# Moving three modulation turns, a Fourier-stage product and the out-projection's order, and a new opening, in a two-layer hybrid transformer step

## The chip, the cores and the metric

The kernel runs on one core of one Trainium2 chip. The metric is the device time of one execution in microseconds (us), lower is better. Engines are named as in the profile: PE (TensorE, matrix products and transposes), DVE (VectorE), ACT (ScalarE), POOL (GpSimd), SP (SyncE, which issues most transfers).

## What is computed

One step of a small diffusion backbone: 128 context tokens and 512 latent tokens (640 in all), width 1024, two layers. Cut to what matters here:

```python
mod = silu(c) @ w_mod[layer] + b_mod[layer]          # two conditioning vectors, 6 x 1024 columns
sh1, sc1, g1, sh2, sc2, g2 = split(mod, 6)
h = rms_norm(x, norm1_w) * (1 + sc1) + sh1
q, k, v, rq, rk, rv, gf, gb, fx = split(h @ w_in)    # 2304 columns
attn = grouped_query_attention(rope(norm(q)), rope(norm(k)), v)
ret  = silu(gf) * norm(retention_fwd(rq, rk, rv)) + silu(gb) * norm(retention_bwd(rq, rk, rv))
four = real(fft2(fx))                                # over positions and 64 channels
x = x + g1 * (concat(attn, ret, four) @ w_out)
h2 = rms_norm(x, norm2_w) * (1 + sc2) + sh2
x = x + g2 * conv_ffn(h2)
```

## The kernel before

Everything runs in float32. Each large product is made of three: operands are split into a leading part and a rest (`w_hi`, `w_lo`, `act_hi`, `act_lo`), and hi*hi, hi*lo and lo*hi are added in PSUM. ACT makes the leading part, DVE the rest. Activations lie with the 1024 features on the partitions in eight blocks k (`x[:, k, :]`, 640 tokens), weights come in units of 256 columns, each split in two halves.

Every engine has its program written out by hand, and engines meet only at counting semaphores. So the order of work on an engine is the order of the code, and an instruction that waits holds back all that is written behind it on its engine. In the input projection the program walks over units u (`U_Q0` ... `U_DFT`), two jobs t each; j = 2u + t numbers the jobs. For `U_RK`, `U_RV` and `U_FX` job 0 is a `token_job` of four 128-token tiles and job 1 the fifth tile. Small work is put between: `mod_tiles` (products of the conditioning vectors with the modulation matrix), `mod_turned(L, r)` (two transposes that turn the r-th 1024 modulation values, copied to `mod_rows` by ACT, back to the partitions), `spread_q`, `keys_turned`, `at_product`.

The small results on PE share one PSUM place called C. The table `C_USE` fixes the order in which it is used in a layer: `take("C", ...)` waits on `c_free` until the reader of the use before has finished, `give` tells the reader. The reader of a turn is `gains(r)` on DVE, the reader of `rkt0` a DVE copy into `rkT`, the reader of `at00` and `at01` is `masked` on DVE. A job's PSUM pair is given back by `a_free` (t = 0) and `b_free` (t = 1).

The opening loads constants, the token rows (two loads under one semaphore), then four blocks b of the first modulation columns (`m_first`, 2 MB each, two loads each; only two blocks fit, so block b waits until block b - 2 has been used). PE transposes all rows, feature block by feature block, then makes the products of block b (`first_products(b)`); ACT copies them to `hf` (`first_rows_out`), PE turns them (`first_turn(b)`), DVE adds the bias (`first_bias`), and only then can ACT and DVE make the operands of feature blocks 2b and 2b + 1 (`first_lead`, `first_rest`) for the first unit, which PE works off feature block by feature block (`first_unit`).

The out projection's first unit (`U_OUT`) goes over eight feature blocks of the mixed heads: blocks 0 to 3 are attention (`o_ok`), 4 and 5 retention (`ret_sum`), 6 and 7 Fourier (`four_lo`, made by `rest_of_four` on DVE). `mixed_in(k)` holds the waits; `totals(3)` are the last softmax sums.

Of the kernel before, what the change touches and what calls it, by code (L numbers as in the profile page):

```python
# [20 lines left out]
P = 128  # L21
D = 1024
KD = D // P
# [60 lines left out]
def uses(*names):  # L84
# [4 lines left out]
C_USE = uses("qbc0", "qbc1", "qbc2", "mod0", "qbc3", "kbc", "vt", "sctx", "rkt0", "mod1", "rkt1",  # L89
             "pk0", "pk1", "tcx", "ocx", "at00", "mod2", "at01", "pk2", "pk3", "four0", "four1", "mod3", "pk4", "pk5", "pk6",  # L90
# [10 lines left out]
def program(nc, x_prompt, x_sample, c, cache_k, cache_v, state_ret, c_ctx, w_mod, b_mod, norm1_w, w_in,  # L101
# [9 lines left out]
    with ExitStack() as ctx:  # L111
# [178 lines left out]
        row_in = sem("row_in")  # L290
# [270 lines left out]
        def _(pe):  # L561
# [28 lines left out]
            def first_params(late):  # L590
                if not late:
                    pe.wait_ge(loads, 16)
# [45 lines left out]
            first_params(False)  # L638
            pe.wait_ge(row_in, 32)
            for k in range(KD):  # L640
                if k >= 2:
                    pe.wait_ge(xt_free[k % 2], k // 2)
                for t in range(NT):
                    ins = pe.transpose(pair[k % 2][:, P * t:P * t + P], rows[:, t, P * k:P * k + P], ident)
                ins.then_inc(xt_ps, 1)
            first_params(True)
            pe.wait_ge(silu_ok, 1)
            first_products(0)
# [3 lines left out]
            ins.then_inc(first_bc, 1)  # L652
            first_turn(0)
            first_products(1)
            first_turn(1)
# [153 lines left out]
            for i in range(2):  # L809
                pe.wait_ge(xt_free[i], 4)  # L810
            first_unit(0, blocks_between)

            for L in range(DEPTH):
# [141 lines left out]

                def beside_fx(i):
                    if i == 1:
                        keys_turned(1)
                    elif i >= 2:
                        early_peak(i - 2)  # L960

                def beside(u):
                    more = {U_RK: beside_rk, U_FX: beside_fx}.get(u)
# [8 lines left out]
                for u in range(U_GF):  # L972
                    for t in range(2):
# [16 lines left out]
                        if j == 14:  # L990
                            mod_turned(L, 2)

# [4 lines left out]
                        if j == 6:  # L997
                            mod_turned(L, 0)
# [266 lines left out]
                order = (4, 5, 6, 7, 0, 1, 2, 3)  # L1265
# [172 lines left out]
        def _(act):  # L1438
# [32 lines left out]
            def first_copy(k):  # L1471

                act.wait_ge(xt_ps, k + 1)
                act.activation(x[:, k, :], pair[1][:, 0:TOK], ACT.Copy).then_inc(xt_free[1], 1)

            def first_square(t):

                ins = act.activation(m_next[:, t % 4, :], rows[:, t, :], ACT.Square, accum_out=rstd[:, NT + t:NT + t + 1])
# [22 lines left out]
            act.sem_inc(sq_ok, KD)  # L1501
            act.wait_ge(prm_ok, 1)
            act.activation(silu_c[:, :, 0:2].rearrange("p k s -> p s k"),
                           prm[:, R_CC:R_N1].rearrange("p (s k) -> p s k", s=2), ACT.Silu).then_inc(silu_ok, 1)
            act.wait_ge(row_in, 32)
            first_square(0)
            first_square(1)
            for i in range(3):
                first_copy(2 * i + 1)
                first_square(2 + i)  # L1510
            first_copy(7)
            split_first(0)
            first_rows_out(0)
            first_lead(0)
            first_rows_out(1)
            first_lead(1)
            first_lead(2)
            first_rows_out(2)
            first_lead(3)
# [345 lines left out]
        def _(dve):  # L1865
# [81 lines left out]
            dve.memset(silu_c[:, :, :], 0.0)  # L1947
            params_out(False)
            for k in range(0, KD, 2):
                dve.wait_ge(xt_ps, k + 1)  # L1950
                tell(dve.tensor_copy(x[:, k, :], pair[0][:, 0:TOK]), xt_free[0])
# [7 lines left out]
            dve.wait_ge(xt_free[1], 4)  # L1959
            for k in range(4):  # L1960
                first_normed(k)
            first_bias(0)
            split(0, 0)
            for k in range(4, KD):
                first_normed(k)
            first_rest(0)
            first_bias(1)
            first_rest(1)
            first_rest(2)
            first_bias(2)  # L1970
            first_rest(3)
# [5 lines left out]
            for L in range(DEPTH):  # L1977
# [57 lines left out]
                for u in range(U_GF):  # L2035
# [3 lines left out]
                    for t in range(2):  # L2039
                        j = 2 * u + t  # L2040
                        if u == U_DFT:
                            if t == 0:
                                gains(2)
                            else:
                                masked(0, 1)
# [10 lines left out]
                        if 2 <= j <= 6:  # L2056
                            powers(j - 2)
                        if 4 <= j <= 7:
                            dve.wait_ge(c_done, NC * L + C_USE[f"qbc{j - 4}"] + 1)
                            tell(dve.tensor_tensor(qT[:, j - 4, :], qT[:, j - 4, :], PC[:, 0:TOK], ALU.mult), c_free)  # L2060
                        if j == 6:
# [709 lines left out]
```

## Time and profile before

| what | value |
|---|---|
| time, median of 3 runs | 1726.54 us (1725.77 to 1729.07) |
| the profiled execution: its own time, its span | 1725.72 us, 1723.9 us |
| PE busy | 1665.4 us, 97% |
| DVE, ACT, POOL busy | 966.8, 584.8, 162.5 us |
| memory traffic | 98 GB/s over the span |

The span is what the profile's rows cover; 1.8 us of the execution's own time lie around it. PE is busy nearly all the time, so what counts is where it waits, and where it runs at the lower of its two clock levels (granted clock 0.50 of full, that is 1.2 instead of 2.4 GHz).

### The profile page before, as it was taken

How to read it: one execution, taken by the hardware profiler on the slowest of the kernel's cores; microseconds unless marked ns; L12 is line 12 of the kernel's file. 1: busy time of each engine (PE TensorE's matmuls, PEld its weight loads, DVE VectorE, ACT ScalarE, POOL GpSimd, SP SyncE). 2: the span in 40 equal slices, each digit the busy share in tenths (PEclk: the TensorE clock that was granted, in tenths of full speed). 3: DMA queues.
4: the chain of work that ended last, by engine and by line, in shares of the span. 5: the costliest groups of instructions: out<-in, count | busy, mean ns of one | idle time of the engine just before them, and what ended most of it. 6: DMA issues, size and time to landing. Idle time of an engine off the chain costs nothing.

```text
span 1723.9 us, 30642 instructions
## 1 busy us (share of the span) xinstructions
PE 1665.4 (97%) x11869; PEld 1523.0 (88%) x11869; DVE 966.8 (56%) x1450; ACT 584.8 (34%) x1054; POOL 162.5 (9%) x140
## 2 busy tenths in 40 slices
PE   5999999999999999999999989999999999999997
PEld 4888785499999999999988878747999999999997
DVE  4335547857654663466563354686676466436654
ACT  5413235526322331233262312453543233213332
POOL 2010016600000000000001000362000000000000
PEclk9999999999999999999999999999999999999999
DMA  9554501033234223222224643102222322222222
GB/s 319 171 205 147 176 21 56 1 104 104 86 124 126 73 73 123 71 76 73 74 89 145 220 148 107 56 1 67 75 62 65 106 63 82 75 73 74 73 74 74
DMA packets 174340, 169.51 MB, mean 98 GB/s; under 512 B 10382, under 2 KB 160996, under 8 KB 173344
## 3 DMA queue, kind: packets, MB, share of 16 engines
q1 hardware_dynamic: 171456, 159.49, 29.3%
q0 software_dynamic: 2784, 8.65, 1.4%
q8 instruction: 68, 1.11, 0.3%
q14 instruction: 32, 0.26, 0.0%
HBM read 159.71 MB, written 8.39 MB: 98 GB/s over the span
## 4 chain that ended last, share of the span: by engine, by line
PE 83%; DVE 9%; ACT 4%; issue 2%; SPq 1%; DMA 1%; DVEq 0%; POOLq 0%; POOL 0%; ACTq 0%
PE psum L564 83%; DVE mx L2189 1%; ACT w_hi L1451 1%; DMA m_first<-in_w_mod_dram 1%; ACT hf L1750 1%; DVE r_bc L2206 1%; DVE w_lo L1878 0%; DVE nbx L2201 0%; SPq L458 0%; SPq L451 0%; ACT x L1553 0%; DVE act_lo L2175 0%; DVE o_raw L2213 0%; ACT qe L1548 0%; DVE act_lo L2219 0%
## 5 line engine op out<-in xcount | busy, mean ns | idle before, releaser
L564 PE MATMUL psum<-act_hi,w_hi 128*128 128x320 f32 x2048 | 499.1, 313 | 9.2 <-DVE act_lo L2224 4.2
L564 PE MATMUL psum<-act_hi,w_lo 128*128 128x320 f32 x2048 | 490.2, 309 | 0.0
L564 PE MATMUL psum<-act_lo,w_hi 128*128 128x320 f32 x2048 | 489.6, 309 | 0.0
L564 PEld LDWEIGHTS psum<-act_hi,w_hi 128*128 128x128 f32 x2048 | 347.0, 188 | 23.3 <-issue 15.8
L564 PEld LDWEIGHTS psum<-act_lo,w_hi 128*128 128x128 f32 x2048 | 348.4, 188 | 0.0
L564 PEld LDWEIGHTS psum<-act_hi,w_lo 128*128 128x128 f32 x2048 | 348.0, 188 | 0.0
L1878 DVE TENSOR_TENSOR w_lo<-w_stage,w_hi 128x1024 fp32r<-128x1024 f32 x192 | 227.4, 1222 | 36.2 <-ACT w_hi L1451 29.3
L1451 ACT ACTIVATE w_hi<-w_stage 128x1024 fp32r<-128x1024 f32 x186 | 187.1, 1048 | 156.3 <-PE psum L564 133.7
L564 PE MATMUL psum<-g_hi,w_hi 128*128 128x320 f32 x704 | 171.3, 310 | 0.0
L564 PE MATMUL psum<-g_lo,w_hi 128*128 128x320 f32 x704 | 170.6, 309 | 0.0
L564 PE MATMUL psum<-g_hi,w_lo 128*128 128x320 f32 x704 | 170.6, 309 | 0.0
L2512 DVE TENSOR_SCALAR cv<-u_sb,conv_l 128x641 f32<-128x641 f32 x88 | 54.0, 613 | 160.5 <-ACTq L1803 160.2
L2679 POOL TENSOR_TENSOR rstd<-vsum,half 128x10 f32<-128x10 f32 (+1 forms) x18 | 26.4, 1465 | 1143.8 <-DVEq L1872 1143.8
L564 PEld LDWEIGHTS psum<-g_hi,w_hi 128*128 128x128 f32 x704 | 120.1, 188 | 0.9 <-issue 0.8
L564 PEld LDWEIGHTS psum<-g_hi,w_lo 128*128 128x128 f32 x704 | 120.3, 188 | 0.0
L564 PEld LDWEIGHTS psum<-g_lo,w_hi 128*128 128x128 f32 x704 | 120.2, 188 | 0.0
L1799 ACT ACTIVATE u_sb<-psum 128x128 f32<-128x128 f32 x84 | 22.5, 268 | 248.6 <-PE psum L564 247.9
L2363 DVE SCALAR_TENSOR_TENSOR x<-psum,mod,x 128x128 f32 (+2 forms) x96 | 36.3, 433 | 100.7 <-PE psum L564 100.7
L2516 DVE SCALAR_TENSOR_TENSOR cv<-u_sb,conv_l,cv 128x641 f32<-128x641 f32 x88 | 78.1, 888 | 12.3 <-DVE cv L2514 8.3
L2514 DVE SCALAR_TENSOR_TENSOR cv<-u_sb,conv_l,cv 128x641 f32<-128x641 f32 x88 | 78.1, 887 | 12.1 <-DVE cv L2512 6.2
L2671 POOL TENSOR_TENSOR x<-x,pt 128x512 f32<-128x512 f32 x60 | 78.5, 1336 | 21.2 <-ACT pt L1655 21.2
L1809 ACT ACTIVATE g_hi<-gf 128x640 f32 (+1 forms) x44 | 32.5, 739 | 136.5 <-DVE gf L2520 136.5
(277 smaller groups left out, 1956.9 us busy)
## 6 DMA issues: line engine op xcount, KB each, us to landing
w_stage<-in_w_up_dram SPq DMA_DIRECT2D x176, 256.0 KB, 3.7
m_stage<-in_w_mod_dram SPq DMA_DIRECT2D x64, 512.0 KB, 4.5
w_stage<-in_w_down_dram SPq DMA_DIRECT2D x80, 256.0 KB, 3.3
w_stage<-in_w_in_dram SPq DMA_DIRECT2D x72, 256.0 KB, 5.5
m_first<-in_w_mod_dram SPq DMA_DIRECT2D x8, 1024.0 KB, 11.5
w_stage<-in_w_out_dram SPq DMA_DIRECT2D x32, 256.0 KB, 5.5
m_next<-in_w_mod_dram POOLq DMA_DIRECT2D x16, 512.0 KB, 5.2
x_keep<-x SPq DMA_DIRECT2D x2, 2560.0 KB, 11.8
```

Source lines behind the costliest of these rows:

```text
L564: return pe.matmul(out, lhs, rhs, start=start, stop=stop, skip_group_check=True)
L1451: act.activation(w_hi[:, u % 2, 1024 * h:1024 * h + 1024], w_stage[:, h, :], ACT.Copy).then_inc(w_hi_ok, 1)
L1750: ins = act.activation(hf[:, k % 3, lo:hi], tn[:, k % 3, lo:hi], ACT.Identity, bias=mod[:, shift + k, g:g + 1], scale=scale[:, k, g:g + 1])
L1799: act.activation(u_sb[:, t, 1:1 + CTX], psum[:, a, 0:CTX], ACT.Copy)
L1809: act.activation(g_hi[:, 2 * i + s, :], gf[:, :], ACT.Copy).then_inc(g_hi_ok, 1)
L1878: dve.tensor_tensor(w_lo[:, u % 2, cols], w_stage[:, h, :], w_hi[:, u % 2, cols].bitcast(F32), ALU.subtract).then_inc(w_split, 1)
L2363: ins = dve.scalar_tensor_tensor(x[:, m, lo:hi], src, mod[:, gains + m, g:g + 1], x[:, m, lo:hi], ALU.mult, ALU.add)
L2512: chain.link(dve.tensor_scalar(cv[:, t, c1], u_sb[:, t, c1], conv_l[:, 1, bass.ds(tile, 1)], conv_l[:, 3, bass.ds(tile, 1)], ALU.mult, ALU ...
L2514: chain.link(dve.scalar_tensor_tensor(cv[:, t, c1], u_sb[:, t, 0:1 + TOK], conv_l[:, 0, bass.ds(tile, 1)], cv[:, t, c1], ALU.mult, ALU.add))
L2516: tell(dve.scalar_tensor_tensor(cv[:, t, c1], u_sb[:, t, 2:3 + TOK], conv_l[:, 2, bass.ds(tile, 1)], cv[:, t, c1], ALU.mult, ALU.add), cv_ok)
L2671: pool.tensor_tensor(total, pt[:, e, 0, :] if t == 1 else total, pt[:, e, t % 3, :], ALU.add).then_inc(p_added, 1)
L2679: pool.tensor_tensor(dst, vsum[:, at % (2 * NT):at % (2 * NT) + w], half[:, 0:w], ALU.pow).then_inc(rs_ok, 1)
```

## The change

The turn of modulation values 0 goes from behind job 6 into the middle of job 7; turn 1 from behind job 11 (and behind `keys_turned(0)`) into job 10, ahead of its fourth tile; turn 2 from behind job 14 into the second Fourier job, ahead of its last four products, with `at_product(0, 1)` now ahead of it. `C_USE` and the places of `gains` on DVE follow. The out projection begins with the retention blocks and two attention blocks, and each block waits for its own operand only. In the opening the rows come in five loads with a semaphore each and are transposed tile by tile; PE spreads the norm ahead of the first products; the turn of block 1 and the products of blocks 2 and 3 move into the first unit.

```diff
-C_USE = uses("qbc0", "qbc1", "qbc2", "mod0", "qbc3", "kbc", "vt", "sctx", "rkt0", "mod1", "rkt1",
-             "pk0", "pk1", "tcx", "ocx", "at00", "mod2", "at01", "pk2", "pk3", "four0", "four1", "mod3", "pk4", "pk5", "pk6",
+C_USE = uses("qbc0", "qbc1", "qbc2", "mod0", "qbc3", "kbc", "vt", "sctx", "mod1", "rkt0", "rkt1",
+             "pk0", "pk1", "tcx", "ocx", "at00", "at01", "mod2", "pk2", "pk3", "four0", "four1", "mod3", "pk4", "pk5", "pk6",
...
-            sp.dma_start(rows[:, 0, :], x_prompt[0]).then_inc(row_in, 16)
-            sp.dma_start(rows[:, 1:NT, :], x_sample[0].rearrange("(t p) n -> p t n", p=P)).then_inc(row_in, 16)
+            sp.dma_start(rows[:, 0, :], x_prompt[0]).then_inc(row_in[0], 16)
+            for t in range(1, NT):
+                sp.dma_start(rows[:, t, :], x_sample[0, P * (t - 1):P * t, :]).then_inc(row_in[t], 16)
...
-                if k in (2, 4):
-                    first_products(k // 2 + 1)
-                    first_turn(k // 2 + 1)
+                if k in (1, 3, 4):
+                    first_turn({1: 1, 3: 2, 4: 3}[k])
+                if k in (1, 3):
+                    first_products(2 + k // 2)
...
+                        if m == 2 and t == 1:
+                            mod_turned(L, 2)
...
+                def beside_rv(i):
+                    if i == 3:
+                        mod_turned(L, 1)
...
-                            tile(u, t, between=(lambda: rotate(2 * u + t - 3)) if 3 <= 2 * u + t <= 6 else None)
+                            tile(u, t, between=(lambda: rotate(2 * u + t - 3)) if 3 <= 2 * u + t <= 6 else
+                                 (lambda: mod_turned(L, 0)) if 2 * u + t == 7 else None)
...
-                        if j == 14:
-                            mod_turned(L, 2)
-
...
-                        if j == 6:
-                            mod_turned(L, 0)
...
-                            mod_turned(L, 1)
...
-                    elif k == 4:
-                        split_wait(L, 2 * U_OUT + 2)
-                        pe.wait_ge(four_lo, 2 * L + 2)
-                        pe.wait_ge(ret_sum, 2 * L + 2)
-                        pe.wait_ge(oc_ok, L + 1)
-                    elif k == 6:
-                        totals(3)
+                    elif k < 6:
+                        if k == 4:
+                            split_wait(L, 2 * U_OUT + 2)
+                            pe.wait_ge(oc_ok, L + 1)
+                        pe.wait_ge(ret_sum, 2 * L + k - 3)
+                    else:
+                        pe.wait_ge(four_lo, 2 * L + k - 5)
+                        if k == 6:
+                            totals(3)
...
-                order = (4, 5, 6, 7, 0, 1, 2, 3)
+                order = (4, 5, 0, 1, 6, 7, 2, 3)
...
+                                if g == 0:
+                                    gains(1)
...
-                        if j == 11:
-                            gains(1)
```

How the instructions move, at three places. First PE's opening, from the products of block 0 on. `m_first,silu_c` are the products of a block, `const,hf` its turn, `const,rstd` the spread of the norm, the rest is the first unit. Before:

```order
L564 MATMUL psum<-m_first,silu_c 32x256 x16
L564 MATMUL psum<-const,rstd 128x128 x5
L564 MATMUL psum<-const,hf 128x2 x4
L564 MATMUL psum<-m_first,silu_c 32x256 x16
L564 MATMUL psum<-const,hf 128x2 x4
L564 MATMUL psum<-act_hi,w_hi 128x320 x2
```

And with the change, up to the products of block 2:

```order
L565 MATMUL psum<-const,rstd 128x128 x5
L565 MATMUL psum<-m_first,silu_c 32x256 x16
L565 MATMUL psum<-const,hf 128x2 x4
L565 MATMUL psum<-m_first,silu_c 32x256 x16
L565 MATMUL psum<-act_hi,w_hi 128x320 x2
L565 MATMUL psum<-act_lo,w_hi 128x320 x2
L565 MATMUL psum<-act_hi,w_lo 128x320 x2
L565 MATMUL psum<-act_hi,w_hi 128x320 x2
L565 MATMUL psum<-act_lo,w_hi 128x320 x2
L565 MATMUL psum<-act_hi,w_lo 128x320 x2
L565 MATMUL psum<-const,hf 128x2 x4
L565 MATMUL psum<-m_first,silu_c 32x256 x16
```

The spread comes ahead of block 0's products, and one feature block of the unit stands between block 1's products and their turn.

Second, PE behind the `rv` unit of a layer, with the semaphores waited for in brackets (`const,rk` is `keys_turned(0)`, `mod_rows` is turn 1, then comes the first tile of `fx`). Before:

```order
L564 MATMUL psum<-m_stage,silu_c 32x256 x3
L882 MATMUL psum<-const,rk 128x128 [waits c_free,tok_ok]
L882 MATMUL psum<-const,rk 128x128 x4
L612 MATMUL psum<-const,mod_rows 128x128 [waits c_free,m_rows_ok]
L612 MATMUL psum<-const,mod_rows 128x128
L564 MATMUL psum<-w_hi,act_hi 128x256 [waits w_split,a_free]
```

And with the change:

```order
L565 MATMUL psum<-m_stage,silu_c 32x256 x3
L886 MATMUL psum<-const,rk 128x128 [waits c_free,tok_ok]
L886 MATMUL psum<-const,rk 128x128 x4
L565 MATMUL psum<-w_hi,act_hi 128x256 [waits w_split,a_free]
L565 MATMUL psum<-w_hi,act_lo 128x256
```

The turn is gone from here; what is left ahead of the tile is its own wait for the PSUM pair.

Third, PE in the second Fourier job (`rqT,rkT` is `at_product(0, 1)`, the `fx` products are the Fourier job). Before:

```order
L612 MATMUL psum<-const,mod_rows 128x128 [waits c_free,m_rows_ok]
L612 MATMUL psum<-const,mod_rows 128x128
L564 MATMUL psum<-rqT,rkT 128x128 [waits c_free]
L564 MATMUL psum<-rqT,rkT 128x128 x4
L564 MATMUL psum<-w_hi,fx_hi 128x512 [waits b_free]
L564 MATMUL psum<-w_hi,fx_hi 128x512 x3
L564 MATMUL psum<-w_hi,fx_lo 128x512 x4
L564 MATMUL psum<-w_lo,fx_hi 128x512 x4
```

And with the change:

```order
L565 MATMUL psum<-rqT,rkT 128x128 [waits c_free]
L565 MATMUL psum<-rqT,rkT 128x128 x4
L565 MATMUL psum<-w_hi,fx_hi 128x512 [waits b_free]
L565 MATMUL psum<-w_hi,fx_hi 128x512 x3
L565 MATMUL psum<-w_hi,fx_lo 128x512 x4
L612 MATMUL psum<-const,mod_rows 128x128 [waits c_free,m_rows_ok]
L612 MATMUL psum<-const,mod_rows 128x128
L565 MATMUL psum<-w_lo,fx_hi 128x512 x4
```

The turn now waits for the reader of `at_product(0, 1)`, not the other way round.

## Rows read from the trace of the kernel before

**Rows 1.** The page, part 1: busy time, share of the span, instructions

```profile
PE 1665.4 (97%) x11869; PEld 1523.0 (88%) x11869; DVE 966.8 (56%) x1450; ACT 584.8 (34%) x1054; POOL 162.5 (9%) x140
```

**Rows 2.** PE's waits, whole span: total us, times, longest us

```profile
PE psum L612 <- DVE rkT L2110: 7.9, 2, 4.0
...
PE psum L564 <- DVE act_lo L2224: 4.2, 2, 2.1
PE psum L564 <- ACT hf L1489: 2.4, 4, 0.7
PE psum L612 <- DVEq L1872: 2.1, 2, 1.1
```

**Rows 3.** Timeline of PE, opening: start us, us, instruction, [idle before, releaser]

```profile
28.44 3.28 PE L564 MATMUL psum<-m_first,silu_c 128*32 128x256 f32 x32 [4.71 <-DMA m_first<-in_w_mod_dram]
32.44 1.05 PE L564 MATMUL psum<-const,hf 128*128 128x2 f32 x8 [0.73 <-ACT hf L1489]
...
37.11 1.93 PE L564 MATMUL psum<-m_first,silu_c 128*32 128x256 f32 x32
39.77 1.05 PE L564 MATMUL psum<-const,hf 128*128 128x2 f32 x8 [0.72 <-ACT hf L1489]
```

**Rows 4.** Timeline of DVE, opening

```profile
30.91 0.82 DVE L1945 TENSOR_TENSOR act_lo<-xn,act_hi 128x640 fp32r<-128x640 f32 x1
...
36.13 0.82 DVE L1945 TENSOR_TENSOR act_lo<-xn,act_hi 128x640 fp32r<-128x640 f32 x1 [1.03 <-ACT act_hi L1499]
```

**Rows 5.** DMA issues, 0 to 60 us: count, KB each, median us to landing

```profile
rows<-in_x_sample_dram SPq DMA_DIRECT2D x1, 2048.0 KB, 9.4
...
rows<-in_x_prompt_dram SPq DMA_DIRECT2D x1, 512.0 KB, 4.1
```

**Rows 6.** Busy time by window, us; PEclk is the granted clock

```profile
164.40:167.60 3.20, 3.20 (x16) 3.20 (x16) 2.54 (x3) 0.00 (x0) 0.00 (x0) 0.50 0.02 5
195.00:201.60 6.60, 6.60 (x20) 5.22 (x20) 1.87 (x5) 0.00 (x0) 0.00 (x0) 0.50 0.57 193
1034.80:1038.10 3.30, 3.30 (x10) 2.52 (x9) 1.23 (x2) 0.00 (x0) 0.00 (x0) 0.50 1.01 356
337.00:339.20 2.20, 0.07 (x3) 0.07 (x1) 2.20 (x3) 2.08 (x3) 1.12 (x1) 1.00 0.00 0
```

**Rows 7.** Timeline of PE, first layer, from `rv` to `fx`

```profile
159.52 0.77 PE L882 MATMUL psum<-const,rk 128*128 128x128 f32 x5
164.24 0.58 PE L612 MATMUL psum<-const,mod_rows 128*128 128x128 f32 x2 [3.95 <-DVE rkT L2110]
...
168.87 0.71 PE L882 MATMUL psum<-const,rk 128*128 128x128 f32 x5
...
172.38 0.85 PE L564 MATMUL psum<-m_stage,silu_c 128*32 128x256 f32 x12
```

**Rows 8.** Timeline of DVE, the same place

```profile
160.68 1.22 DVE L2104 SCALAR_TENSOR_TENSOR rv<-rv_sum,psum 128x1024 f32<-128x1024 f32 x1
162.14 0.43 DVE L2103 TENSOR_REDUCE rv_sum<-psum 128x4 f32<-128x256 f32 x1 [0.24 <-DVE rv L2104]
```

**Rows 9.** Timeline of PE, first layer, the two Fourier jobs

```profile
185.78 1.19 PE L564 MATMUL psum<-w_hi,fx_hi 128*128 128x512 f32 x4
...
189.25 1.07 PE L564 MATMUL psum<-w_lo,fx_hi 128*128 128x512 f32 x4
...
191.69 0.44 PE L612 MATMUL psum<-const,mod_rows 128*128 128x128 f32 x2
194.39 1.91 PE L564 MATMUL psum<-rqT,rkT 64*128 64x128 f32 x10 [2.25 <-DVEq L1872]
...
202.23 1.07 PE L564 MATMUL psum<-m_stage,silu_c 128*32 128x256 f32 x16
```

**Rows 10.** Timeline of DVE, the same place (`masked(0, 1)`)

```profile
196.34 1.56 DVE L2022 TENSOR_TENSOR x<-psum,const 128x640 f32<-128x640 f32 x2 [1.02 <-PE psum L564]
```

**Rows 11.** Timeline of DVE, out projection (`last_sum`)

```profile
341.00 1.28 DVE L2232 TENSOR_TENSOR x<-x,pt 128x512 f32<-128x512 f32 x2
```

More of the change, by code:

```diff
@@ L289, in program @@
         const_in = sem("const_in")
-        row_in = sem("row_in")
+        row_in = [sem(f"row_in{t}") for t in range(NT)]
         loads_late = sem("loads_late")
@@ L636, in first_turn @@
                 ins.then_inc(first_turned, 1)
[L638 to L644, printed above, removed]
+            pe.wait_ge(loads, 16)
+            for t in range(NT):
+                if t == 2:
+                    first_params(False)
+                pe.wait_ge(row_in[t], 16)
+                if t >= 2:
+                    pe.wait_ge(xt_free[t % 2], t // 2)
+                for k in range(KD):
+                    ins = pe.transpose(pair[t % 2][:, P * k:P * k + P], rows[:, t, P * k:P * k + P], ident)
                 ins.then_inc(xt_ps, 1)
             first_params(True)
-            pe.wait_ge(silu_ok, 1)
-            first_products(0)
             pe.wait_ge(first_rs, 1)
@@ L803, in blocks_between @@
             def blocks_between(k):
-                if k in (2, 4):
-                    first_products(k // 2 + 1)
-                    first_turn(k // 2 + 1)
-            for i in range(2):
-                pe.wait_ge(xt_free[i], 4)
+                if k in (1, 3, 4):
+                    first_turn({1: 1, 3: 2, 4: 3}[k])
+                if k in (1, 3):
+                    first_products(2 + k // 2)
+            pe.wait_ge(xt_free[0], 3)
+            pe.wait_ge(xt_free[1], 2)
             first_unit(0, blocks_between)
@@ L962, in beside @@
                 def beside(u):
-                    more = {U_RK: beside_rk, U_FX: beside_fx}.get(u)
+                    more = {U_RK: beside_rk, U_RV: beside_rv, U_FX: beside_fx}.get(u)
                     def between(i):
@@ L1468, in lead, with first_copy @@
                 ins.then_inc(told, 1)
-            def first_copy(k):
-                act.wait_ge(xt_ps, k + 1)
-                act.activation(x[:, k, :], pair[1][:, 0:TOK], ACT.Copy).then_inc(xt_free[1], 1)
+            def first_copy(t):
+                act.wait_ge(xt_ps, t + 1)
+                act.activation(x[:, :, P * t:P * t + P], pair[1].rearrange("p (k n) -> p k n", k=KD), ACT.Copy).then_inc(xt_free[1], 1)
             def first_square(t):
+                act.wait_ge(row_in[t], 16)
                 ins = act.activation(m_next[:, t % 4, :], rows[:, t, :], ACT.Square, accum_out=rstd[:, NT + t:NT + t + 1])
@@ L1504, in _ @@
                            prm[:, R_CC:R_N1].rearrange("p (s k) -> p s k", s=2), ACT.Silu).then_inc(silu_ok, 1)
[L1505 to L1511, printed above, removed]
+            first_square(3)
+            first_copy(3)
+            first_square(4)
+            first_rows_out(0)
             split_first(0)
-            first_rows_out(0)
             first_lead(0)
+            first_lead(1)
             first_rows_out(1)
-            first_lead(1)
             first_lead(2)
+            first_lead(3)
             first_rows_out(2)
-            first_lead(3)
             first_lead(4)
@@ L1947, in _, with first_copy @@
             dve.memset(silu_c[:, :, :], 0.0)
+            def first_copy(t):
+                dve.wait_ge(xt_ps, t + 1)
+                tell(dve.tensor_copy(x[:, :, P * t:P * t + P], pair[0].rearrange("p (k n) -> p k n", k=KD)), xt_free[0])
+            first_copy(0)
             params_out(False)
-            for k in range(0, KD, 2):
-                dve.wait_ge(xt_ps, k + 1)
-                tell(dve.tensor_copy(x[:, k, :], pair[0][:, 0:TOK]), xt_free[0])
+            first_copy(2)
+            first_copy(4)
             dve.wait_ge(first_ss, 1)
@@ L1958, in _ @@
             dve.wait_ge(first_bc, 1)
-            dve.wait_ge(xt_free[1], 4)
-            for k in range(4):
+            dve.wait_ge(xt_free[1], 2)
+            for k in range(6):
                 first_normed(k)
             first_bias(0)
-            split(0, 0)
-            for k in range(4, KD):
-                first_normed(k)
+            split_half(0, 0, 0)
             first_rest(0)
+            first_rest(1)
+            split_half(0, 0, 1)
+            first_normed(6)
+            first_normed(7)
             first_bias(1)
-            first_rest(1)
             first_rest(2)
+            first_rest(3)
             first_bias(2)
-            first_rest(3)
             first_rest(4)
@@ L2057, in _ @@
                             powers(j - 2)
+                        if j == 7:
+                            gains(0)
                         if 4 <= j <= 7:
```

15 lines of the change are left out of this document (8 added, 7 removed).

## The prediction

> **What bounds the kernel now.** I read the page's busy shares first: PE is busy 1665.4 of 1723.9 us [rows 1], so an edit can win only where PE stands still or runs at its lower level. Next the list of what PE waited for, over the whole span [rows 2]: it names the places that the change touches, each met once in a layer. Turn 1 waits 7.9 us in all for the DVE copy into `rkT`, turn 0 2.1 us, the out projection 4.2 us for `rest_of_four`, and the opening 2.4 us for ACT's copies into `hf`. Then the timelines at these places, because a wait in a sum does not say what is late next. Last the windows with the granted clock: behind the wait of turn 1 the level is 0.50 for 3.2 us, behind the wait in the Fourier stage for 6.6 us in the first layer and 3.3 us in the second [rows 6]. There 256-column products run at about half pace, so a wait costs more than its own length.
>
> **The change, part by part.** The sum is made against the profiled execution, 1725.72 us; the median of the runs lies 0.8 us above it.
>
> *Opening, 2.2 us.* PE stands 4.71 us until block 1 lands and starts its products at 28.44 [rows 3]. Nothing in front of that point can be won: all that the new row loads, the tile-wise transposes and the early spread give ends in a longer wait for the same block. The table load that ACT's square and SiLU now need between them, and the wider copies, are also in front of it, and are hidden as long as the first operands are ready when the products of block 1 end. They were ready at 30.91 + 0.82 = 31.73 before [rows 4], the products ended at 28.44 + 3.28 = 31.72 [rows 3], and now the work ahead of these operands starts sooner. Behind that point PE waited three times for a copy into `hf`, 0.73, 0.72 and, alike, 0.72 us ([rows 3], of the 2.4 in [rows 2]); now a feature block of the unit or the next block's products cover each copy. Is the cover long enough? From the start of turn 1 to the end of the rest of feature block 2 it was 36.13 + 0.82 - 32.44 = 4.5 us [rows 3, 4]. In the new order turn 1 (0.9), the products of block 2 (1.93) and feature block 1 stand between, a feature block being half of 37.11 - 32.44 - 0.9, so 1.9 [rows 3]: 4.7 in all. It fits by 0.2, and the later copies stand behind two feature blocks, so I take all 2.2 and keep 0.7 to 2.2 as bounds (one wait surviving twice over). Block 3's load still starts when block 1's products end, and its products come some 4 us sooner than before; that lies inside the bound.
>
> *Turn 0, 2.1 us.* PE waited 1.07 us in each layer for the reader of `qbc2` [rows 2]. Half a job later that reader is long done, and the turn's own time stays. `gains(0)` then runs half a job ahead of the spread that waits for it. No new wait.
>
> *Turn 1, 6.6 us.* Before, PE started `keys_turned(0)` at 159.52, waited 3.95 us in front of turn 1, ran a tile partly at the lower level and reached `keys_turned(1)` at 168.87 [rows 7]. With the turn gone, what is late next is the PSUM pair of that tile: DVE gives it back after the `rv` step, 160.68 + 1.22, and 0.24 on, at 162.14 [rows 8]. DVE now does `gains(1)` before it, which I put at 0.3 (0.17 is the shortest step of that kind, and each chained step adds 0.24 as in [rows 8]), so 162.45. A tile at the full level is 172.38 - 168.87 = 3.51 with the transposes in it, 3.1 without [rows 7]. So `keys_turned(1)` starts at 165.55: 3.3 us sooner, in two layers 6.6. About 1.8 us of idle stay. In its new place the turn waits for ACT's exponentials; `gains(1)` comes on DVE behind work that waits for the same exponentials, so PE is there first. Behind the turn on PE are two tiles; if it waited there, they and then DVE's `rv` step would be late, up to the 3.3.
>
> *Fourier stage, 5.8 us.* Before, turn 2 started at 191.69, `at_product(0, 1)` waited 2.25 us for its reader, and the next `mod_tiles` began at 202.23 [rows 9]. Now `at_product(0, 1)` starts at 191.69 without a wait, since its place is free once `masked(0, 0)` is done. It and the first eight products take what the same pieces take in job 0, 189.25 - 185.78 = 3.47 [rows 9]; turn 2 is reached at 195.16. It then waits for `masked(0, 1)`. On DVE this step could start at 196.34 - 1.02 = 195.32 [rows 10], less 0.3 for `gains(2)`, now behind it; plus 1.56 and 0.24 it is done at 196.85. So a wait of 1.7 us takes the place of 2.25. The turn (0.25) and the rest of the job (1.4, from 189.25 to the 1.0 us of `mod_tiles` ahead of 191.69) end at 198.5: 3.7 us sooner. In the second layer the low stretch was 3.3 us shorter [rows 6], worth 1.6, so 2.1 there. This stands on the clock staying up.
>
> *Out projection, 4.2 us.* The two waits of 2.1 us go [rows 2]: blocks 4, 5, 0 and 1 have had their operands for a while. What could be late next are the last sums, whose addends are ready at 341.00 + 1.28 = 342.3 [rows 11]. They now stand behind four feature blocks of 1.9, so at about 337 + 7.5 = 344.5: no wait. The step that follows them (DVE's last head) gets 1.6 us less time on the clock, but ahead of its user stand seven further parts of a unit. I cost that at nothing; up to 1 us per layer if DVE were later.
>
> Sum: 2.2 + 2.1 + 6.6 + 5.8 + 4.2 = 20.9, hence 1704.8; 1705 with a little of the median's distance.
>
> **The rivals.** *The clock falls at the two waits that stay* (1.8 and 1.7 us a layer). For it: a wait of 2.25 us was followed by the low level in both layers [rows 6, 9]. Against it: the 2.1 us ahead of the out projection were not; the window over that wait shows 1.00 [rows 6]. Price: 3.2 us at half level cost 1.6 behind turn 1, the Fourier stretches 3.3 and 1.6; with both places in both layers 1.6 + 1.6 + 3.3 + 1.6 = 8.1, so 1713; one place alone 1708 to 1710.
>
> *The turn-1 wait only changes its name.* If DVE reaches the `rv` step 3.3 us later (because `gains(1)` holds it up), the 6.6 are lost: 1711.5. Against it: PE passes the turn a tile and a half ahead of DVE.
>
> *The row loads make everything behind them late.* One row load of 512 KB took 4.1 us, the one of 2048 KB 9.4 [rows 5]. Were five taken in turn at 4.1, the rows would end at about 21.5 instead of 11, and block 1 would land up to 10 us later: 1715. Against it: the 2048 KB took 9.4 us, not four times 4.1 = 16.4, so a good part of the 4.1 is paid once and not for each 512 KB in a row. The Trainium skill ("DMA: Bandwidth & Descriptors", section "Bandwidth", its rule to batch transfers to at least 1 MiB for three quarters of the peak) speaks against this split. By an estimate from that page the 2.5 MB would end some 3 us later and the sum would be about 1708; the opening's block 1 in the changed trace decides.
>
> *Slower than before.* The wait now stands inside the Fourier job; if the level stayed at 0.50 through the gates behind it, each microsecond there costs half of one. To eat 20.9 and 3.4 (0.2%) more it needs 24 us at half level in each layer beyond what was lost before; the longest stretch seen is 6.6 us [rows 6]. With 30 us per layer it is 1731.
>
> **How the numbers follow.** Forecast as worked out 0.63, its own range 1702 to 1708 (DVE steps a few tenths shorter at the four remaining waits below, the opening's 0.7 and 1 us per layer in the out projection above). Clock falling 0.20; turn 1 unchanged 0.07; late rows 0.05; slower 0.03; others within 0.2% 0.02. The range 1702 to 1713 reaches to the clock case and takes in turn 1. A difference of 0.2% (3.4 us) is about what a measurement of this kernel can tell from none: faster 0.95, same 0.02, slower 0.03.
>
> **What would show it.** Right: PE's list has no wait for `hf`, for `rkT` or for `rest_of_four`; a wait of about 1.8 us in front of `fx`'s first tile in both layers, and one of about 1.7 us at turn 2, both followed by products at full pace; the first unit's last feature block ends about 2 us sooner after block 1's products. Wrong: windows at 0.50 behind these two waits, block 1's products starting later than 28.4, or a new wait in the `rv` unit or ahead of `U_OUT`'s last feature block.

## The result and the profile after

The changed kernel takes 1701.67 us (median; 1700.6 to 1704.11), the kernel before, run beside it, 1726.42 us: a ratio of 0.9856, 95% interval 0.9839 to 0.9873, so 24.75 us faster. The profiled execution has a time of its own of 1702.52 us and a span of 1700.7, 23.2 us less than the profiled execution of before in both. The forecast was 1705, its range 1702 to 1713: the time lies 0.3 us below the range.

The page's first part, against [rows 1]: PE is busy 5.8 us less, with as many products as before.

```profile
PE 1659.6 (98%) x11869; PEld 1520.2 (89%) x11869; DVE 966.5 (57%) x1449; ACT 586.8 (35%) x1053; POOL 162.8 (10%) x140
```

What PE waited for over the whole span, against [rows 2] (total us, times, longest):

```profile
PE psum L565 <- DVEq L1878: 6.2, 7, 2.1
...
PE psum L565 <- DVE mx L2200: 5.2, 11, 0.9
PE psum L565 <- DMA m_first<-in_w_mod_dram: 3.1, 1, 3.1
...
PE psum L612 <- DVEq L1878: 2.8, 2, 1.4
...
PE psum L565 <- ACT hf L1495: 0.7, 1, 0.7
```

The waits for `rkT` and for `rest_of_four` are gone, of four for `hf` one is left (block 0's, ahead of block 1's landing). The third row is that landing. L612 <- DVEq is now turn 2, and in the first row the two longest stand ahead of `fx`. Left out are, among others, the waits of the opening ahead of that landing (5.8 us for the first rows, 3.0 us for the norm).

PE in the opening, against [rows 3]. Block 1's products start 0.3 us sooner, at half pace for the most part as before, and the later turns and products follow without a wait:

```profile
24.00 1.05 PE L565 MATMUL psum<-const,hf 128*128 128x2 f32 x8 [0.73 <-ACT hf L1495]
28.14 3.64 PE L565 MATMUL psum<-m_first,silu_c 128*32 128x256 f32 x32 [3.08 <-DMA m_first<-in_w_mod_dram]
...
33.79 0.95 PE L565 MATMUL psum<-const,hf 128*128 128x2 f32 x8
34.67 1.93 PE L565 MATMUL psum<-m_first,silu_c 128*32 128x256 f32 x32
...
53.78 0.56 PE L565 MATMUL psum<-act_hi,w_hi 128*128 128x320 f32 x2 [0.72 <-ACTq L1577]
```

The last row begins the second unit. Before, it began 2.48 us later:

```profile
56.26 0.56 PE L564 MATMUL psum<-act_hi,w_hi 128*128 128x320 f32 x2 [0.72 <-ACTq L1571]
```

The rows, now in five loads, have all landed at 12.4 us (the last load is issued at 3.13 and takes 9.3), before at 11.1. Block 1 is not later for it.

PE from `rv` to `fx` in the first layer, against [rows 7]: the two products of `const,rk` are `keys_turned(0)` and `keys_turned(1)`, the row between is `fx`'s first product.

```profile
156.18 0.77 PE L886 MATMUL psum<-const,rk 128*128 128x128 f32 x5
158.99 0.39 PE L565 MATMUL psum<-w_hi,act_hi 128*128 128x256 f32 x1 [2.04 <-DVEq L1878]
161.97 0.71 PE L886 MATMUL psum<-const,rk 128*128 128x128 f32 x5
```

From the first to the last it takes 5.79 us (9.35 before). In the second layer the same wait is followed by products of 0.41 instead of 0.28 us, and `keys_turned(1)` comes 4.48 us behind `fx`'s first product, not 2.98:

```profile
987.92 0.58 PE L565 MATMUL psum<-w_hi,act_hi 128*128 128x256 f32 x1 [2.06 <-DVEq L1878]
988.29 0.41 PE L565 MATMUL psum<-w_hi,act_lo 128*128 128x256 f32 x1
...
992.40 0.71 PE L886 MATMUL psum<-const,rk 128*128 128x128 f32 x5
```

DVE at the same place in the first layer, against [rows 8]. The `rv` step ends at 157.56 + 1.22 = 158.78, and 0.2 later PE goes on:

```profile
155.97 0.43 DVE L2113 COPY rv_ctx<-psum 128x256 f32<-128x256 f32 x1
156.31 1.22 DVE L2116 TENSOR_REDUCE rv_sum<-psum 128x16 f32<-128x1024 f32 x1
157.56 1.22 DVE L2117 SCALAR_TENSOR_TENSOR rv<-rv_sum,psum 128x1024 f32<-128x1024 f32 x1
```

The second Fourier job, against [rows 9]: turn 2 in its new place, with the rest of the job and the next `mod_tiles` behind it at full pace.

```profile
189.65 0.41 PE L612 MATMUL psum<-const,mod_rows 128*128 128x128 f32 x2 [1.42 <-DVEq L1878]
189.81 1.17 PE L565 MATMUL psum<-w_lo,fx_hi 128*128 128x512 f32 x4
...
191.36 0.85 PE L565 MATMUL psum<-m_stage,silu_c 128*32 128x256 f32 x12
```

DVE there: the first of its four small copies and the step `masked(0, 1)`, which ends the wait at turn 2, and the first copy of before.

```profile
187.20 0.29 DVE L2059 COPY dft_y<-dft_y 128x255 f32<-128x255 f32 x1
...
187.80 1.55 DVE L2034 TENSOR_TENSOR x<-psum,const 128x640 f32<-128x640 f32 x2
```

```profile
194.42 0.30 DVE L2048 COPY dft_y<-dft_y 128x255 f32<-128x255 f32 x1
```

The out projection starts at 326.84 without a wait, and the last sums come up at 334.07 without one:

```profile
326.84 0.56 PE L565 MATMUL psum<-act_hi,w_hi 128*128 128x320 f32 x2
...
334.07 1.08 PE L565 MATMUL psum<-x,const 128*64 128x512 f32 x4
```

Windows of the changed kernel (busy time of PE, PEld, DVE, ACT, POOL; then the granted clock), as in [rows 6], followed by two of the kernel before in its softmax part, which the prediction did not look at:

```profile
159.00:162.40 3.40, 3.40 (x28) 3.40 (x29) 3.10 (x5) 0.00 (x0) 0.00 (x0) 1.00 0.33 127
189.60:193.00 3.40, 3.35 (x48) 2.51 (x50) 0.74 (x5) 1.22 (x5) 0.00 (x0) 1.00 0.73 249
257.30:260.70 3.40, 3.40 (x11) 2.15 (x11) 2.93 (x4) 2.35 (x4) 3.40 (x3) 0.53 0.00 0
...
987.90:991.30 3.40, 3.38 (x16) 3.39 (x17) 3.07 (x5) 0.00 (x0) 0.00 (x0) 0.50 0.32 130
```

```profile
1106.60:1110.00 3.40, 3.40 (x9) 1.27 (x8) 3.09 (x5) 1.96 (x4) 3.27 (x3) 0.52 0.00 0
1147.60:1151.00 3.40, 3.40 (x10) 0.76 (x8) 3.08 (x5) 0.00 (x0) 0.47 (x1) 0.53 0.00 0
```

A stretch at 0.50 is each time some 3.4 us long and loses 1.7 us of full clock. I call it a fall; one of 6.6 us, as in [rows 6], counts as two. Behind the opening, the profile before has seven falls, the profile after two. Left out of these counts, here and below, are the opening and the last 13 us, where every profile has one or two falls more.

Where the 23.2 us came from, by the start of the same instructions in both traces, step by step (first layer, then second): opening 2.48; turn 0 1.06 and 1.06; turn 1 3.35 and 1.82; Fourier 3.96 and 2.41; softmax part -0.79 (the fall at 257) and +1.10 and +1.61 (the falls at 1106 and 1147, gone); out projection 2.24 and 2.15; turn 3 0.28; the end 0.5. So a fall that comes or goes in the softmax part changes the time by 0.8 to 1.6 us.

### The profile page after: what moved, and what is told of

It reads as the page before. It is cut to its first block, busy times and chain, and to the rows that moved or that the text cites. A ratio compares the mean times of both kernels' runs of the same rounds, so it can differ in the third digit from the quotient of the medians.

```text
span 1700.7 us, 30647 instructions
## 1 busy us (share of the span) xinstructions
PE 1659.6 (98%) x11869; PEld 1520.2 (89%) x11869; DVE 966.5 (57%) x1449; ACT 586.8 (35%) x1053; POOL 162.8 (10%) x140
## 4 chain that ended last, share of the span: by engine, by line
PE 85%; DVE 8%; ACT 3%; issue 2%; SPq 1%; DMA 1%; DVEq 0%; POOLq 0%; POOL 0%; ACTq 0%
PE psum L565 84%; DVE mx L2200 1%; ACT w_hi L1456 1%; DMA m_first<-in_w_mod_dram 1%; ACT hf L1756 1%; DVE w_lo L1884 1%; SPq L459 0%; DVE nbx L2212 0%; DVE x L2034 0%; ACT x L1559 0%; DVE act_lo L2186 0%; SPq L452 0%; ACT qe L1554 0%; DVE mx L2040 0%; DVE kp L2105 0%
## 5 line engine op out<-in xcount | busy, mean ns | idle before, releaser
L565 PEld LDWEIGHTS psum<-act_hi,w_hi 128*128 128x128 f32 x2048 | 346.9, 188 | 20.9 <-issue 13.5
```

The costliest lines, as they stand in the source:

```text
L565: return pe.matmul(out, lhs, rhs, start=start, stop=stop, skip_group_check=True)
```

## The experiments

In the table the ratio is to the kernel before on the same chip, whose medians were 1727.38, 1726.42 and 1726.1 us for the three groups. The clock is the mean granted clock of a run, lowest and highest of the runs.

| kernel | us, median | ratio, 95% interval | clock |
|---|---|---|---|
| `only_opening` | 1721.15 | 0.9961, 0.9948 to 0.9974 | 0.987 to 0.990 |
| `only_turns` | 1718.02 | 0.9943, 0.9921 to 0.9966 | 0.989 to 0.995 |
| `only_fourier` | 1720.03 | 0.9954, 0.9935 to 0.9972 | 0.991 to 0.993 |
| `only_out` | 1722.04 | 0.9973, 0.9959 to 0.9987 | 0.987 to 0.992 |
| `before_again` (one run) | 1726.05 | | 0.989 |
| `after_again` | 1702.04 | 0.9850, 0.9832 to 0.9869 | 0.993 to 0.994 |
| `keys_later` | 1698.57 | 0.9829, 0.9814 to 0.9845 | 0.995 to 0.996 |
| `turn2_later` | 1701.92 | 0.9844, 0.9827 to 0.9861 | 0.990 to 0.996 |
| `both_later` | 1695.12 | 0.9818, 0.9801 to 0.9835 | 0.993 to 0.996 |
| `split_later` | 1694.66 | 0.9816, 0.9800 to 0.9833 | 0.992 to 0.996 |
| `rows_two` | 1707.07 | 0.9888, 0.9872 to 0.9904 | 0.992 to 0.993 |
| `no_opening` | 1708.82 | 0.9896, 0.9879 to 0.9914 | 0.992 to 0.995 |

### One part alone, on the kernel before

`only_opening` takes the opening's edits, for instance

```diff
-            sp.dma_start(rows[:, 1:NT, :], ...).then_inc(row_in, 16)
+            for t in range(1, NT):
+                sp.dma_start(rows[:, t, :], ...).then_inc(row_in[t], 16)
```

> The kernel before with the new opening alone; the turns, the Fourier job and the out projection as before. Theory (each part gives what its own stretch of the trace shows, and the parts add up): the first unit starts 2.5 us sooner, as in the changed kernel (53.78 against 56.26), and everything behind it keeps its length, so about 2.5 us, 1724. Rival one (row loads late): block 1's products start after 28.4. Rival two (the 2.7 us of the whole gain that the five steps do not account for belong to the opening): 4 us or more, 1722 or less. If a stretch in the softmax part differs in length without an edit there, the granted clock in it shows whether it is the level.

The second unit starts 3.0 us sooner than in the first profile of before, in a span 4.6 us shorter, with seven falls as there. Block 1's products start at 27.53, so the first rival is out. By medians it is 6.2 us faster (0.9948 to 0.9974: 4.5 to 9). The trace bears out the size at the unit's start; the median is nearer to the second rival, which `no_opening` takes up.

`only_turns` takes turns 0 and 1:

```diff
+                def beside_rv(i):
+                    if i == 3:
+                        mod_turned(L, 1)
...
                             keys_turned(0)
-                            mod_turned(L, 1)
```

> The kernel before with turns 0 and 1 moved, and nothing else. Theory: 2.1 us for turn 0, 3.3 us for turn 1 in a layer where the clock stays at 1.00 behind the wait ahead of fx's first tile, 1.8 in one where it falls: 8.7 us with no fall, 7.2 with one, 5.7 with two, so 1717.7 to 1720.7. The wait ahead of fx is about 2.0 us in both layers. Rival (the wait only changes its name): 2.1 us alone, 1724.

As expected, 2.04 us stay ahead of `fx`, without a fall in the first layer and with one in the second: 3.4 and 1.9 us at turn 1's place, 1.07 at each turn 0. By medians it is 9.4 us (interval 5.9 to 13.6), more than the 7.2 that the theory gives with one fall. The rival of the mere new name is out.

`only_fourier` takes the Fourier step:

```diff
+                        if m == 2 and t == 1:
+                            mod_turned(L, 2)
-                        if j == 14:
-                            mod_turned(L, 2)
```

> The kernel before with turn 2 put into the second Fourier job, masked(0,1) ahead of gains(2) and of the first copies, and nothing else. Theory: 4.0 us in the first layer and 2.4 in the second, as in the changed kernel: 6.4, so 1720. The wait at turn 2 is about 1.4 us and is followed by 1.00. Rival (the gain needs the earlier arrival at the job): under 4 us, with 0.50 behind the wait.

3.97 and some 2.4 us by the trace, turn 2 waits 1.4 us, no fall behind it. The rival is out. The median says 7.4 (4.8 to 11.2).

`only_out` takes the order of the feature blocks:

```diff
-                order = (4, 5, 6, 7, 0, 1, 2, 3)
+                order = (4, 5, 0, 1, 6, 7, 2, 3)
```

> The kernel before with the order 4, 5, 0, 1, 6, 7, 2, 3 of the out projection's feature blocks, and nothing else. Theory: the two waits of 2.1 us go, 4.2 us, so 1722, and no stretch ahead of the out projection changes its length. Rival (what the five steps do not account for in the whole gain lies in the second out projection): 6 to 7 us, 1719.5.

2.15 and 2.19 us at its place in the trace: there the rival, which puts more into the second out projection, is out. The medians, 5.3 us with an interval of 2.2 to 7.1, can't tell the two apart. And the stretches ahead of it did change their length, by a fall at several places, though no instruction there differs (the span is 7.9 us shorter, with five falls for seven). So what a profile shows at a place without an edit can be 1 to 2 us off from one execution to the next.

### Does the program settle the falls?

`before_again` and `after_again` are the two kernels once more, without an edit.

> The kernel before once more, to see at which waits its clock falls in another execution. Theory: behind the four longest waits inside the stream (3.95 us at turn 1 and 2.25 us in the Fourier job, in both layers) it falls again, one or two pieces of 1.7 us each; behind the short waits in the softmax part (1106 and 1147 in the first profile) and behind the 2.1 us ahead of the out projection it may or may not. Rival (the falls belong to the program): seven pieces in all, at the same places.

> The changed kernel once more, to see what differs from one execution to the next. Theory (the clock falls in pieces of 3.4 us at 0.50, each losing 1.7 us, and where it falls behind a short wait is not settled by the program alone): the steps of the schedule stand where they stood to within 0.5 us, but the places at 0.50 (988 and 257 in the first profile) need not be the same, and the times of the runs follow their granted clock, 1.7 us for 0.001 of it: 1699 to 1704 at clocks of 0.995 to 0.992. Rival (the falls belong to the program): again one fall ahead of fx in the second layer and one at 257, and no spread with the clock.

Windows of the second profile of before (columns as above):

```profile
164.60:168.00 3.40, 3.40 (x18) 3.40 (x18) 2.53 (x3) 0.00 (x0) 0.00 (x0) 0.53 0.02 5
195.00:200.00 5.00, 5.00 (x20) 4.02 (x20) 2.05 (x5) 0.00 (x0) 0.00 (x0) 0.66 0.80 278
267.00:271.00 4.00, 4.00 (x12) 1.83 (x10) 3.67 (x5) 2.45 (x4) 4.00 (x3) 0.57 0.01 2
338.90:342.30 3.40, 3.40 (x14) 3.40 (x14) 2.91 (x4) 0.00 (x0) 0.00 (x0) 0.50 0.00 0
```

The first two are the places of [rows 6], the second with one fall now and not two. The other two, in the softmax part of the first layer and behind the 2.1 us ahead of its out projection, stood at 1.00 before. This execution has eight falls, and none at 1147. In the second profile of the changed kernel the one at 257 is gone and one at 159 has come, ahead of which PE waited the same 2.0 us as in the first, where the window shows 1.00. So the falls at short waits are not the program's alone, and the rival falls. The Trainium skill ("TensorE: Matmul & The Clock Gate", section "Part 1: The HAM clock gate (the "warmup" mystery)") says of the slow products at a kernel's start that their number varies between runs of one kernel. The traces show the same for the falls further on: eight and seven in two executions of the kernel before.

All fourteen profiles together, by the wait that stands in front:

| wait of PE | us | waits | followed by a fall |
|---|---|---|---|
| turn 1, old place | 3.95 | 10 | 10 |
| `at_product(0, 1)`, old place | 2.25 | 10 | 10 |
| ahead of the out projection, old order | 2.1 | 10 | 3 |
| ahead of `fx`, turn 1 moved, keys as changed | 2.0 | 12 | 7 |
| turn 2, new place | 1.4 | 12 | 0 |
| first softmax head | 0.3, 0.2 | 28 | 14 |
| second softmax head | 0.9 | 28 | 4 |

A fall can begin during the wait or up to 2.1 us behind it.

The times follow: in 22 runs of the kernel before they go from 1723.43 us (clock 0.991) to 1731.62 (0.986), 0.8 us for each us of full clock lost (a straight line through them); in four of the changed one from 1700.6 (0.995) to 1704.11 (0.993).

### The two waits that stayed

`keys_later` moves DVE's second group of keys behind the copy into `rkT`:

```diff
-                            for g in range(2):
-                                ...                     # keys of group g
+                            key_group(0)
+                            gains(1)
...
                             dve.tensor_copy(rkT[:, j - 11, :], ...)
+                        if j == 11:
+                            key_group(1)
```

> The changed kernel, with DVE's second group of keys (3.8 us) moved from ahead of the rv step to behind the copy into rkT. Theory (the wait ahead of fx's first tile is the rv step's, and that step is late because the keys stand ahead of it): DVE starts the rv step about 3.4 us sooner, the PSUM pair comes free before PE wants it, and 2.04 us go in each layer, 4.1, with up to 1.7 more where the clock fell behind that wait: 1696 to 1697.6. Rival one (the rv step isn't late because of the keys, its operands are): the wait stays, 1701.7. Rival two (the keys, now late, hold up early_peak or the copy into rkT): a new wait of 1 to 2 us before early_peak, 1699 to 1701.

The wait ahead of `fx` is gone in both layers, and with it every fall between the opening and the last 13 us (the end has two, at 1685.5 and 1695.8). One of 0.9 us for the second copy into `rkT` takes part of it back, as the second rival had it:

```profile
PE psum L612 <- DVEq L1878: 2.9, 2, 1.4
PE psum L565 <- DVEq L1878: 2.1, 5, 1.0
...
PE psum L565 <- DVE rkT L2123: 1.9, 2, 0.9
```

3.5 us faster than `after_again` by medians, between the theory and that rival. The waits account for 2 x (2.04 - 0.92) = 2.2; the rest is about what one fall costs, and the profile has two fewer.

`turn2_later` moves turn 2 on, behind the `mod_tiles` of job 15:

```diff
-                        if m == 2 and t == 1:
-                            mod_turned(L, 2)
+                        if j == 15:
+                            mod_turned(L, 2)
```

> The changed kernel, with turn 2 moved from the middle of the second Fourier job to behind the mod_tiles that follow that job. Theory: masked(0,1) on DVE is over about when the turn comes up (2.4 us later on PE than now), so the wait of 1.42 us goes in each layer, 2.8 in all: 1698.9. Nothing else is late, since gains(2) and the second copies wait for that job's output anyway. Rival (the wait moves on): a wait of the same length at the turn's new place or ahead of early_peak, 1701.7.

Its own stretch is 1.0 to 1.1 us shorter in either layer, not 1.4: a wait of 0.43 us ahead of an `early_peak` comes in its place, so the rival has a part of it.

```profile
196.90 0.61 PE L565 MATMUL psum<-kp,qe 128*128 128x512 f32 x2 [0.43 <-DVEq L1878]
```

The medians show none of it (1701.92 against 1702.04). This profile has five falls, and its runs lie between 1698.99 and 1705.21 at clocks of 0.996 to 0.990: the falls cover a step of 2.2 us.

> The changed kernel with both moves: the second group of keys behind the copy into rkT, and turn 2 behind the mod_tiles that follow the second Fourier job. Theory: the two gains add, 4.1 + 2.8 = 6.9 at an unchanged clock, and the granted clock is no lower than before, so 1693 to 1695. Rival (shorter waits only bring on others, DVE being as long as before): 1699 or more.

1695.12, 6.9 us under `after_again`, with no fall behind the opening in its profile. That is the 4.1 + 2.8 of the theory, but not for its reason: the waits of 0.92 and 0.43 us are still there in both layers, so the two steps make 2.2 + 2.1 = 4.3 us. The other 2.6 is about what the two falls cost that the profile of `after_again` has and this one has not. The two steps add; that the total agrees with the theory is luck.

`split_later` is that kernel with DVE's split of the Fourier weights behind the second copy into `rkT`:

```diff
-                    split(L, u + 1)
+                    if u != U_FX:
+                        split(L, u + 1)
...
                         if j == 12:
+                            split(L, u + 1)
```

> The kernel with both moves (keys behind the copy into rkT, turn 2 behind the mod_tiles), and DVE's split of the Fourier weights (2.36 us) put behind its second copy into rkT instead of ahead of it. Theory: the wait of 0.92 us ahead of the first early_peak, which that copy ends, goes in both layers, 1.8 us: 1693.3, nothing later is held up since the split's result is used 18 us on. Rival (the maxima, now behind the split, hold up the second early_peak): a wait of about 1 us there, 1695.

The wait of 0.9 is gone from both layers and no other has come. By the same instructions in the traces that gives 0.96 and 0.97 us; a fall at 1078 takes 0.85 back. By medians 0.5 us, inside the interval. It has the lowest median here, 1694.66, 7 us under the changed kernel's.

### The opening

`rows_two` loads the rows in two transfers again, the rest as changed:

```diff
-            for t in range(1, NT):
-                sp.dma_start(rows[:, t, :], ...).then_inc(row_in[t], 16)
+            sp.dma_start(rows[:, 1:NT, :], ...).then_inc(row_in[1], 16)
```

> The changed kernel with its rows in two loads, as before (one of 512 KB and one of 2048 KB), the rest of the opening as changed. Theory (block 1's landing bounds the opening, and the rows are hidden in front of it): block 1's products start at 28.1 to 28.5 either way, 1702. Rival one (five loads make what is behind them late): block 1 lands sooner than 28.1, up to 3 us, 1699. Rival two (row by row is what lets the spread be early enough): products at or after 29, or a wait behind them, 1703 or more.

```profile
27.97 1.93 PE L564 MATMUL psum<-m_first,silu_c 128*32 128x256 f32 x32
31.79 0.53 PE L564 MATMUL psum<-act_hi,w_hi 128*128 128x320 f32 x2 [1.89 <-DVE act_lo L1950]
...
34.19 1.71 PE L564 MATMUL psum<-const,hf 128*128 128x2 f32 x8
35.83 3.64 PE L564 MATMUL psum<-m_first,silu_c 128*32 128x256 f32 x32
```

```profile
28.00:31.00 3.00, 1.90 (x33) 0.91 (x32) 1.82 (x5) 2.97 (x6) 0.00 (x0) 1.00 1.06 346
32.60:36.00 3.40, 3.40 (x21) 3.38 (x23) 3.40 (x5) 0.43 (x1) 0.00 (x0) 0.54 1.07 351
36.00:39.40 3.40, 3.40 (x33) 1.19 (x29) 1.16 (x4) 2.91 (x5) 0.00 (x0) 0.50 1.10 351
```

Two of these windows in the changed kernel:

```profile
28.00:31.00 3.00, 2.86 (x28) 1.38 (x32) 1.96 (x3) 1.62 (x3) 0.00 (x0) 0.50 1.07 343
32.60:36.00 3.40, 3.40 (x44) 2.87 (x46) 0.91 (x4) 0.70 (x2) 0.00 (x0) 1.00 0.94 300
```

This is the second rival, by its wait behind the products. Block 1's products run at 27.97, without a wait and at full pace, so the landing no longer bounds; the spread, everything behind it and so `act_lo` are 3 us later than in the changed kernel (PE's second row of transposes waits 3.6 us for the 2 MB, there 0.4 for the first 512 KB). PE then waits 1.89 us for `act_lo`. That wait by itself costs almost nothing against the changed kernel, whose first unit starts at 31.71 and this one's at 31.79, because there block 1's products ran at half pace and ended no sooner. The 3 us come behind it: the clock falls twice from 32.9 on, where the changed kernel shows 1.00, which has its two falls under block 1's products instead. Whether the late operands brought the falls to this place is not shown. The second unit starts 3.0 us later; by medians the kernel is 5.0 us slower, with three falls behind the opening for two. The Trainium skill's rule to batch transfers ("DMA: Bandwidth & Descriptors", section "Bandwidth") would prefer these two loads. The measurement goes against it here: in the window from 28 to 31 us 343 and 346 GB/s move, in either kernel about the same, but with five loads the first latent rows are there 3 us sooner.

`no_opening` is the changed kernel with the old opening (the diff is that of `only_opening`, backwards).

> The changed kernel with the opening as before; the turns, the Fourier job and the out projection as changed. Theory (the opening gives what the first unit's start shows): 2.5 to 3.3 us slower than the changed kernel, 1704.5 to 1705.3, with the rest of the trace as in the changed kernel. Rival (the opening gives the 6.2 us of the run with the opening alone, the surplus coming from falls of the clock that it spares): 1708.

The second unit starts at 56.59, 2.8 us later than in the changed kernel, and the span is 4.0 us longer with two falls in either: this is within 0.7 us of the theory. The medians say 6.8 us, the rival.

The start of the second unit in all profiles settles the size of the step itself: 56.26 to 56.66 in the six with the old opening, 53.27 to 54.72 in the seven with the new one and five loads. Between the means that is 2.6 us, near the theory. What the medians have on top lies elsewhere. A part of it lies around the span, where no profile shows it: half of the 70 runs with the old opening whose span is on record take 2.3 to 3.1 us more than it, the other half 1.7 to 1.9, and all 44 with the new opening 1.7 to 1.9. That is some 0.4 us on average; its cause is open. The rest may be the clock's: the five runs of `no_opening` go from 1706.44 us (clock 0.995, the profiled one) to 1711.37 (0.992), those of the changed kernel from 0.995 to 0.993. The opening's own falls are in these clocks, two in each profile with the old opening, two to four with the new one, so the runs of `no_opening` hold a fall or so more behind it on average. Whether the opening spares these falls or five runs drew them, no run here settles.

## Why the prediction was nearly right, and where it failed

*Opening, 2.2 us:* 2.48 at the second unit in the two profiles, 2.6 between the means of thirteen; the three waits went. The bounds 0.7 to 2.2 left no room upwards, though block 1's products start anywhere from 27.34 to 28.68 with the new opening (28.34 to 28.57 with the old), so that single profiles differ by 1.5 to 3.4 us. The condition that the prediction set, first operands ready when block 1's products end, held (28.65 against 31.78). The rival of the late rows is out: they have landed 1.3 us later and block 1 has not. That 1.3 us is also less than the some 3 us that the prediction estimated.

*Turn 0, 2.1 us:* 2.12.

*Turn 1, 6.6 us:* 3.35 in the first layer, as worked out (3.3), with a wait of 2.04. The 1.8 was a slip: by the rows used, PE is done at 159.52 + 0.77 and goes on at 162.45, which makes 2.16. In the second layer 1.82: the rival's falling clock, at one of its four places, took 1.5 (two of four in `after_again`). What spoke against that rival was one execution, and its window ended at 339.20, where PE had just gone on. `before_again` fell behind both waits of 2.1 us ahead of the out projection.

*Fourier stage, 5.8 us:* 6.4. The wait was 1.42 and not 1.7, since DVE's four small copies took 0.6 us (187.20 to 187.80) and not the 0.9 of before (194.42 to 195.32), and it is followed by 1.00 in all twelve cases.

*Out projection, 4.2 us:* 2.24 and 2.15, and nothing new behind it.

These come to 20.5 against 20.9. The other 2.7 of the 23.2 us lie where nothing was edited: softmax part 1.9, turn 3 and the end 0.8. That the sum came out near is in part luck: the fall in the second layer took 1.5 away and the softmax part gave 1.9.

**The step that failed is the low end of the range, and in it a term that the sum put at nothing: the clock in the stretches that nobody edits.** "Its own range 1702 to 1708" lets the time fall below the sum by "DVE steps a few tenths shorter" alone, and the falls enter only as a rival, upwards. But the profile of before carried seven falls, of which the prediction read the five at turn 1 and in the Fourier jobs; the two in the softmax part (1106, 1147) it took as fixed. They were gone in the profile after, worth 1.10 and 1.61 us, and one at 257 had come, worth 0.79: 1.9 us in all, 2.7 with turn 3 and the end, where the sum has 0. Such falls come and go with the execution, on either side. Two more or fewer are 1.6 to 3.2 us, so the low end should have lain at 1699 to 1700. The mechanism of each step was right; what was mis-sized is the clock's share. The runs' medians give 24.75 us and the two profiles 23.2; runs of one kernel differ by more than that. The miss itself is small against this spread: the median lies 0.3 us below the range, and of the four runs, 1700.6 to 1704.11, two lie inside it.

## What to carry to other kernels

Count the stretches at the lower clock over the whole profile first, and take their number times their price as a term with a spread of its own, before an edit of a few us is read from a profile or from medians. A wait of PE that is followed by the lower clock in each execution is worth more than its length (a fall cost 0.8 to 1.6 us here): look at what the engine it waits for does ahead of the awaited step, and move what is not needed until later behind it (3.8 us of keys here, then a split of 2.4). Split a first load when the first consumer needs only a part of it, even where the rate doesn't gain: the operands behind it were ready 2.9 us sooner here.

## What the runs showed of the hardware

The length of the wait does not settle alone whether the clock falls: 2.25 us in the Fourier job did in ten of ten cases, 2.0 to 2.1 us elsewhere in ten of 22, waits of 0.2 to 0.3 us in the softmax part in 14 of 28, of 0.9 us there in four of 28, and 1.4 us in the Fourier job in none of twelve. Nor does a fall always begin right behind the wait: in the changed kernel PE went on at 256.74 in the softmax part, and the clock stood at 1.00 until 257 and at 0.74 from 257 to 258. What decides it is not worked out here.
